# Moving six weight low halves per layer from GpSimd to VectorE in a two-block transformer kernel

**Profile.** The page is one execution under the profiler, slowest core; times in us unless marked ns, Lnnn a source line. Parts: engine busy times, 40 slices in busy tenths (PEclk is TensorE's granted clock), DMA queues, the critical chain, the costliest instruction groups (busy, mean ns, idle before and its releaser), DMA issues.

```text
span 800.0 us, 9880 instructions; the slowest of 8 cores (794.0 to 800.0 us)
## 1 busy us (share of the span) xinstructions
PE 723.9 (90%) x3507; PEld 579.5 (72%) x3507; DVE 533.4 (67%) x962; ACT 425.2 (53%) x751; POOL 162.1 (20%) x97
## 2 busy tenths in 40 slices
PE   3999999978999999999996998979979997799994
PEld 3887787856645799878785754769858875587773
DVE  5895664963365625226497356478899877599997
ACT  4434454855153443336384545267686564477773
POOL 0865231352022055412045220000000000000000
PEclk9999999997999999999998799989989897678887
DMA  8552120322011053212043303856497998799990
GB/s 245 113 148 81 48 73 27 106 68 67 22 48 51 0 131 110 76 40 79 27 145 98 113 1 81 248 164 211 122 308 254 281 308 252 201 271 293 293 282 15
DMA packets 73490, 110.03 MB, mean 138 GB/s; under 512 B 7150, under 2 KB 37858, under 8 KB 73442
## 3 DMA queue, kind: packets, MB, share of 16 engines
q1 hardware_dynamic: 73442, 109.41, 46.4%
HBM read 109.13 MB, written 0.26 MB: 137 GB/s over the span
## 4 chain that ended last, share of the span: by engine, by line
PE 57%; DVE 26%; ACT 10%; issue 6%; DMA 1%; DVEq 0%; ACTq 0%
PE psum L623 35%; DVE w_lo L1468 7%; ACT w_hi L1062 5%; PE psum L863 2%; PE psum L587 2%; PE psum L865 2%; PE psum L757 2%; PE psum L652 2%; PE psum L817 2%; PE psum L653 2%; PE psum L654 2%; PE psum L816 2%; PE psum L763 1%; PE psum L837 1%; PE psum L882 1%
## 5 line engine op out<-in xcount | busy, mean ns | idle before, releaser
L2224 POOL TENSOR_TENSOR w_lo<-w_raw,w_hi 128x1024 fp32r<-128x1024 f32 (+3 forms) x53 | 126.0, 2395 | 300.3 <-ACT w_hi L1062 297.5
L623 PE MATMUL psum<-a_hl,w_hi 128*128 128x512 f32 (+2 forms) x480 | 140.6, 379 | 2.7 <-DVE a_hl L1526 2.7
L623 PE MATMUL psum<-w_hi,a_hl 128*128 128x512 f32 (+2 forms) x432 | 134.6, 393 | 2.4 <-DVE a_hl L1526 2.4
L623 PEld LDWEIGHTS psum<-w_hi,a_hl 128*128 128x128 f32 x432 | 94.4, 233 | 14.0 <-POOL w_lo L2224 1.8
L623 PEld LDWEIGHTS psum<-a_hl,w_hi 128*128 128x128 f32 x480 | 89.6, 195 | 18.7 <-DVE a_hl L1526 2.3
L623 PE MATMUL psum<-a_hl,w_lo 128*128 128x512 f32 (+2 forms) x240 | 91.0, 379 | 0.0
L623 PE MATMUL psum<-w_lo,a_hl 128*128 128x512 f32 (+2 forms) x216 | 84.7, 392 | 0.0
L1062 ACT ACTIVATE w_hi<-w_raw 128x1024 fp32r<-128x1024 f32 (+3 forms) x72 | 71.7, 1023 | 17.2 <-DMA w_raw<-in_w_in 8.9
L623 PEld LDWEIGHTS psum<-w_lo,a_hl 128*128 128x128 f32 x216 | 50.2, 232 | 5.2
L623 PEld LDWEIGHTS psum<-a_hl,w_lo 128*128 128x128 f32 x240 | 46.8, 195 | 7.6
L863 PE MATMUL psum<-w_hi,own_hl 128*128 128x512 f32 x96 | 45.3, 472 | 3.5 <-DVE own_hl L1524 2.0
(11 more groups left out here) (353 smaller groups left out, 1553.2 us busy)
## 6 DMA issues: line engine op xcount, KB each, us to landing
w_raw<-in_w_in SPq DMA_DIRECT2D x33, 512.0 KB, 4.4
w_raw<-in_w_out SPq DMA_DIRECT2D x14, 512.0 KB, 3.8
a_raw<-in_w_gate_up SPq DMA_DIRECT2D x26, 256.0 KB, 8.5
w_late<-in_w_gate_up SPq DMA_DIRECT2D x16, 256.0 KB, 6.9
w_late<-in_w_down SPq DMA_DIRECT2D x8, 512.0 KB, 11.3
w_more<-in_w_in SPq DMA_DIRECT2D x7, 512.0 KB, 6.2
w_ffn<-in_w_gate_up SPq DMA_DIRECT2D x14, 256.0 KB, 7.7
w_raw<-in_w_in SPq DMA_DIRECT2D x7, 448.0 KB, 3.7
```

Of the source, the lines that this page charges most:

```text
L623: ins = nc.tensor.matmul(ps, lhs, rhs, start=(first and k == 0 and i == 0), stop=(final and k == total - 1 and i == 2))
L2224: g.tensor_tensor(w_lo[:, u % HRING, 0:kk * n_], raw_view(u), w_hi[:, u % HRING, 0:kk * n_].bitcast(F32), ALU.subtract).then_inc(sems["w_s ...
```

**Starting point.**

| what | value |
|---|---|
| three timed runs, median | 802.2 us (801.2 to 820.98) |
| profiled execution, its own time | 801.67 us |
| its span, slowest core (3) | 800.0 us, mean granted clock 0.922 |
| spans of the 8 cores | 794.0 to 800.0 us |
| TensorE busy | 723.9 us, 90% |
| VectorE busy | 533.4 us, 67% |
| ScalarE busy | 425.2 us, 53% |
| GpSimd busy | 162.1 us, 20% |
| chain that ended last, by engine | PE 57%, DVE 26%, ACT 10%, issue 6%, DMA 1% |
| low halves on GpSimd, 128x1024 and smaller | 2395 ns mean |
| low halves on VectorE from `w_late` | 1184 ns mean |

**Computes.**

```python
for l in range(DEPTH):                      # DEPTH = 2, 512 tokens, width 1024
    h = rmsnorm(x, norm_g[l])
    z = h @ w_in[l]
    (g_q, g_k, g_v, g_lr, g_gate, c_q, c_kv, k_pe, m_gate) = jnp.split(z, split_idx, axis=-1)
...
    o_gla = gla_mix(...) * jax.nn.silu(g_gate)
    q = (rmsnorm(c_q, mla_q_norm_g[l]) @ w_uq[l]).reshape(B, S, MLA_HEADS, MLA_QK)
    kv = (rmsnorm(c_kv, mla_kv_norm_g[l]) @ w_ukv[l]).reshape(B, S, MLA_HEADS, MLA_NOPE + MLA_DV)
...
    q = rmsnorm(q, q_head_g[l])
    k = rmsnorm(k, k_head_g[l])
    q = jnp.concatenate([q[..., :MLA_NOPE], apply_rope(q[..., MLA_NOPE:], cos, sin)], axis=-1)
    k = jnp.concatenate([k[..., :MLA_NOPE], apply_rope(k[..., MLA_NOPE:], cos, sin)], axis=-1)
    o_mla = block_causal_attention(q, k, v) * jax.nn.silu(m_gate)
    x = x + jnp.concatenate([o_gla, o_mla], axis=-1) @ w_out[l]
```

**Change tried.** A second list names the units of the layers whose low halves VectorE makes: the last two of the four `mg` units and the four `wog` units. GpSimd makes the others, as before. VectorE makes each `mg` half before one of its two `k_sq` products. The GLA normalisation on VectorE is moved behind the query's reciprocal root, with one `wog` half ahead of it and two behind, and the last `wog` half stands behind the rotation of the queries. ScalarE rounds the first two `mg` units before its copies of the GLA outputs, and the first three `wog` units before its scalings of the keys and of the queries.

```diff
-    on_dve = [u >= first_own for u in range(n_units)]
+    by_vector = {u for l in range(DEPTH) for key in (("mg", l), ("wog", l, 0), ("wog", l, 1))
+                 for u, _ in blocks[key][2 if key[0] == "mg" else 0:]}
+    on_dve = [u >= first_own or u in by_vector for u in range(n_units)]
...
             for m in (2, 3):
                 gate_of(m)
+            if known is not None:
+                round_until(blocks[("mg", l)][2][0])
             for i in range(4):
                 tp, par = i // 2, i % 2
                 ps = bank_of("go", l, tp, par)
...
-            if known is not None:
-                round_until(blocks[("wog", l, 0)][0][0])
             for name, head_at, width, rs_at in (("k", k_m, NOPE, RS), ("q", q_m, QK, RQ)):
+                if known is not None:
+                    round_until(blocks[("wog", l, 0)][0][0] + (1 if name == "k" else 3))
                 act.wait_ge(sems[name + "_rs"], at(name + "_rs", l))
...
-        split, look_ahead = [first_own], [LOOK_DVE]
+        split, look_ahead = [0], [LOOK_DVE]
...
-            lo_until(blocks[("mg", l)][2][0])
+            mg_units = [u for u, _ in blocks[("mg", l)]]
             for b in range(2):
+                lo_until(mg_units[2 + b] + 1)
                 for t in range(T):
                     dve.wait_ge(sems["k_copied"], at("k_copied", l, b, t))
                 heads = k_m[:, :, 2 * b:2 * b + 2, :]
...
-            rsqrt(16, 1.0 / GDV, STEP, ss=GLA_SS, to=GLA_RS)
-            dve.wait_ge(*dve.last)
-            v.tensor_tensor(o_g[:, :, :].rearrange('p t (h d) -> p (t h) d', h=GH), o_g[:, :,
-                :].rearrange('p t (h d) -> p (t h) d', h=GH), st[:, GLA_RS:GLA_RS + 16].unsqueeze(2).to_broadcast([P,
-                16, GDV]), ALU.mult).then_inc(sems["og_norm"], dve.mark("og_norm", l))
-            lo_until(blocks[("wog", l, 0)][0][0])
             n_t = T - t0
             for b in range(2):
                 for t in range(t0, T):
                     dve.wait_ge(sems["q_copied"], at("q_copied", l, b, t))
             rsqrt(16, 1.0 / QK, ("q_rs", l), ss=QS, to=RQ)
-            lo_until(blocks[("wog", l, 1)][0][0])
+            lo_until(blocks[("wog", l, 0)][1][0])
+            rsqrt(16, 1.0 / GDV, STEP, ss=GLA_SS, to=GLA_RS)
+            dve.wait_ge(*dve.last)
+            v.tensor_tensor(o_g[:, :, :].rearrange('p t (h d) -> p (t h) d', h=GH), o_g[:, :,
+                :].rearrange('p t (h d) -> p (t h) d', h=GH), st[:, GLA_RS:GLA_RS + 16].unsqueeze(2).to_broadcast([P,
+                16, GDV]), ALU.mult).then_inc(sems["og_norm"], dve.mark("og_norm", l))
+            lo_until(blocks[("wog", l, 1)][1][0])
             q_pe = q_m[:, t0:T, :, NOPE:QK]
...
             rotate(q_r[:, t0:T, :, :], q_pe, MH, ("q_roped", l), angle0=0 if l == 0 else T, tiles=n_t,
                    halves=(q_rope_a, q_rope_b))
+            lo_until(blocks[("wog", l, 1)][1][0] + 1)
+
             def gla_lo(h):
```

More of the change, by code:

```diff
@@ L1852, in _ @@
                         [P, T, 2, ROPE]), ALU.mult).then_inc(sems["k_roped"], dve.mark("k_roped", l))
+            n_t = T - t0
+            for b in range(2):
+                for t in range(t0, T):
+                    dve.wait_ge(sems["q_copied"], at("q_copied", l, b, t))
+            rsqrt(16, 1.0 / QK, ("q_rs", l), ss=QS, to=RQ)
+            lo_until(blocks[("wog", l, 0)][1][0])
             rsqrt(16, 1.0 / GDV, STEP, ss=GLA_SS, to=GLA_RS)
```

**Outcome.** The edit saved 0.9% of the run time.

The changed kernel takes 794.92 us (median of 6 runs) beside 802.16 us before (6 runs). The ratio is 0.991 with a 95% interval of 0.9895 to 0.9925.

The account below looks back on a forecast made before the run. In each layer's head stage TensorE was taken to wait for VectorE, which GpSimd stretches. Gains: layer 0 8.1 - 1.2 - 2.7 = 4.2 us, layer 1 8.3 - 1.2 - 1.8 = 5.3, about 9.5; forecast 793 us, range 789 to 799.

Parts of the forecast that it names:

- TensorE waiting for VectorE: Head stage, layer 0: TensorE finishes the memory-gate product by 172 us, then idles until VectorE reaches the GLA outputs at 182.27 us.
- Rotation: Four VectorE rotations per layer shorten: 8.1 us less in layer 0, 8.3 in layer 1, against one 1.18 us half behind.
- Wait for the roundings, layer 0: VectorE waits for memory-gate rounding before the second k_sq: key scale near 158.5 instead of 151.5 us, 2.7 us lost.
- The same sum in layer 1: Layer 1's loss from waiting for the roundings, with later key and query scaling: 1.8 us.
- three in its wait for the query scaling: VectorE makes three of the four low halves taken off GpSimd while it waits for the query scaling, 5.78 us idle.
- Reaching the end: Nearly all of the about 9.5 us gained was expected to reach the kernel's end, since the second block follows in order.
- The strongest way to the other side: VectorE's waits for two memory-gate roundings delay normalised GLA outputs until TensorE stands behind its memory-gate product: 804 us or more.

**Why the prediction came out right, and which term was off.**

The prediction was 793 us within 789 to 799; measured were 794.9 us. That is 7.3 us less than before, where the forecast's sum had 9.5 and its final figure 9.2.

**Main cause of the outcome.** In each layer GpSimd had made four low halves while VectorE rotated the queries, and each half held up one VectorE operation: 2.7 us instead of 0.69. The change takes them out of the way. With these four halves moved to VectorE, behind the rotation, and nothing else changed, the kernel went from 801.1 to 792.9 us. But the change gives most of what it could have gained back: by making VectorE split the memory-gate units ahead of the squares of the keys, it lets VectorE stand 10.7 and 2.6 us for ScalarE's roundings in layer 0, 9.2 and 1.6 us in layer 1. With the same six halves on VectorE and only those two put behind the key scale, the kernel took 781.4 us, 13 us less than with the change.

**TensorE waiting for VectorE.** The prediction had TensorE through with the memory-gate product by 172 us in layer 0 and idle until VectorE takes up the GLA outputs. Before, the product ended at 170.3 us, and between 172 and 183 us TensorE was busy 2.6 of 11 us. Right, but for short transposes.

**Rotation.** Forecast were 8.1 us less in layer 0 and 8.3 in layer 1, against one half of 1.2 us behind it: 6.9 and 7.1 us net. Measured from q_m to the first ytmp, 13.90 became 6.86 us and 12.96 became 5.80: 7.0 and 7.2 us. Right.

**Wait for the roundings, layer 0.** Forecast were a key scale ready 7.0 us later and a query scaling ending 2.7 us later. From the last sum of squares, k_r began 7.4 us and q_m 2.9 us later. Right.

**The same sum in layer 1, the term that was mis-sized.** The prediction put the loss at 1.8 us, by ScalarE's side alone, and that side was right: ScalarE had the queries ready 1.9 us later than before. But VectorE took them up 3.4 us later. ScalarE was through at 424.21 us, and VectorE came at 425.77 us. The words that failed are "three in its wait for the query scaling", which counted the three halves as free. The change had also put the GLA normalisation behind the query's reciprocal root, into the same wait. From the end of that root VectorE had 8.3 us of work to do in either layer. ScalarE needed 8.3 us for its part in layer 0, where both ended together, and only 6.9 us in layer 1, where it scales twelve pieces instead of sixteen. That is 1.6 of the 2.2 us by which the forecast sum was too large.

**Reaching the end.** Forecast was nearly all of it. At VectorE's first ytmp the gains are 4.1 and 3.8 us. At the table load of the softmax they are 3.8 and 3.5 us, 7.3 in all, and 7.3 were measured. Right; the 0.6 us lost between the two are the rest of the difference, and what they are was not isolated.

**The strongest way to the other side**, TensorE standing behind its memory-gate product for the normalised GLA outputs, didn't come: VectorE did stand for the roundings, but the transposes of the normalised outputs began at 169.33 us, right behind the product.

**What the prediction didn't see** is that the order of the roundings had taken the first two memory-gate halves out of the way of the keys' squares by itself. With only that order changed, the squares took 1.23 us each with all halves on GpSimd, and the kernel took 794.0 and 796.2 us, about as with the whole change. Nor did it see that the wait for the roundings could be avoided by placing the two halves later. That the forecast came so near therefore says little of how good the change is.

A rule for such collisions is in the Trainium skill, page "SBUF — State Buffer", section "Who interferes with whom": a VectorE instruction with two SBUF inputs, or in a two-port mode, and a GpSimd instruction that reads SBUF take the shared ports in turn, and the later one is blocked until the first ends. The trace agrees: of the two squares of the keys that ran 6.50 us together before, each ended about 1.1 us after one of GpSimd's halves (140.33 and 143.68 us, ends of the squares 141.4 and 144.8 us). GpSimd's timeline before, and the second square in the chain that ended last:

```profile
137.93 2.40 POOL L2224 TENSOR_TENSOR w_lo<-w_raw,w_hi 128x1024 fp32r<-128x1024 f32 x1 [18.11 <-ACT w_hi L1062]
141.08 2.60 POOL L2224 TENSOR_TENSOR w_lo<-w_raw,w_hi 128x1024 fp32r<-128x1024 f32 x1 [0.74 <-ACT w_hi L1062]
```

```profile
141.41 3.37 DVE k_sq L1837
```

**What to carry to other kernels.**

Count collisions, not busy time: an engine that is 20% busy cost the one on the path about 2 us for each of its operations that met one there, more than the 1.2 us that the operation took when the other engine made it itself. Before moving work onto an engine that works in order, look up when its input is made: placed behind the steps that others wait for, two halves cost nothing that could be measured (781.4 us, and 780.5 us with them on GpSimd), and ahead of them 13 us. And when work is put into a wait, do the sum for each layer or shape on both sides of the wait, with all that the change puts there, since the side that ends last can change.

**What the runs showed of the hardware.**

- A VectorE operation of 16 columns, 0.17 us by itself, took 2.16 to 2.34 us when a GpSimd subtraction of 128x1024 had begun just before it. It hit `TENSOR_TENSOR`, `SCALAR_TENSOR_TENSOR` and `TENSOR_SCALAR` alike, floating point and integer. That `TENSOR_SCALAR` with one tensor input is among them goes with the same section of "SBUF — State Buffer" in the Trainium skill, which counts it among the operations that can enter a two-port mode.
- GpSimd is held up too: four halves beside the rotations took 10.81 us, 2.70 each, where one by itself took 2.40 us.
- A `TENSOR_REDUCE` didn't hold it up. In layer 1 before, the reduction of k_sq ran from 406.43 to 408.72 us and a half on GpSimd from 406.63 us, in its plain 2.40 us. The small addition behind the reduction then took 0.32 us and ended at 409.07 us, just after the half (409.03 us).
- TensorE's granted clock fell to 0.50, its lower level of 1.2 GHz, after the waits in this stage (TensorE busy 1.51 us of 5 between 172 and 177 us before, 1.21 us of 5 after) and stayed at 1.00, 2.4 GHz, with the two memory-gate halves placed later, where it was busy 3.31 us of 5. From the first ytmp to the table load the changed kernel took 32.23 us in layer 0 and 27.35 in layer 1, the one with the halves later 30.59 and 25.15: 1.6 and 2.2 us beside the wait itself. A core of the changed kernel whose clock came back sooner took 30.57 us in layer 0.
